# When fp32 weights are cast inside DRAM, and when the first bf16 slabs are written back

**Trace summary.** The page is one execution under the profiler, slowest core; times in us unless marked ns, Lnnn a source line. Parts: engine busy times, 40 slices in busy tenths (PEclk is TensorE's granted clock), DMA queues, the critical chain, the costliest instruction groups (busy, mean ns, idle before and its releaser), DMA issues.

```text
span 4031.6 us, 58280 instructions; the slowest of 8 cores (4018.9 to 4031.6 us)
## 1 busy us (share of the span) xinstructions
PE 3909.3 (97%) x19828; PEld 1933.5 (48%) x19828; DVE 1881.9 (47%) x3295; ACT 1723.0 (43%) x2828; POOL 216.2 (5%) x542
## 2 busy tenths in 40 slices
PE   7898999999999999999999999999999999999998
PEld 3343444444444444444444445544445655456655
DVE  6633753372372463455346337345336353363432
ACT  5413543362362453454445335435335444353332
POOL 0000210010010010000000001001001000010000
PEclk9998999999999999999999999999999999999999
DMA  8598889654454454454455456555455665455565
GB/s 267 178 238 222 204 215 196 187 170 153 149 194 152 152 189 153 146 177 166 155 174 171 152 172 201 173 173 172 153 170 197 201 211 196 151 189 203 199 215 188
DMA packets 184657, 738.17 MB, mean 183 GB/s; under 512 B 22416, under 2 KB 29584, under 8 KB 179344
## 3 DMA queue, kind: packets, MB, share of 16 engines
q1 hardware_dynamic: 182768, 708.74, 53.7%
q0 software_dynamic: 1600, 25.69, 4.3%
HBM read 712.33 MB, written 73.40 MB: 195 GB/s over the span
## 4 chain that ended last, share of the span: by engine, by line
PE 90%; DMA 5%; DVE 2%; issue 1%; ACT 1%; SPq 0%; DVEq 0%; POOL 0%; ACTq 0%; POOLq 0%
PE PS L499 90%; DMA RG<-wbf 2%; DMA wbf<-RG 1%; DMA XR<-wsrc 1%; DMA X<-wsrc 1%; DVE RG L537 0%; DVE X L517 0%; SPq L541 0%; DVE H L517 0%; DVE ARENA L517 0%; DVE XG L528 0%; ACT R L533 0%; ACT R L532 0%; DVE GT L517 0%; ACT SQC L512 0%
## 5 line engine op out<-in xcount | busy, mean ns | idle before, releaser
L499 PE MATMUL PS<-XG,RG 128*128 128x512 bf16 (+3 forms) x12624 | 2506.1, 359 | 37.7 <-DMA RG<-wbf 12.3
L499 PEld LDWEIGHTS PS<-XG,RG 128*128 128x128 bf16 x12624 | 1234.7, 98 | 1275.7 <-issue 58.3
L499 PE MATMUL PS<-ARENA,RG 128*128 128x512 bf16 (+2 forms) x4784 | 974.4, 363 | 0.5 <-DMA RG<-wbf 0.5
L499 PEld LDWEIGHTS PS<-ARENA,RG 128*128 128x128 bf16 x4784 | 468.8, 98 | 486.2 <-issue 5.9
L512 ACT ACTIVATE SQO<-PS 128x512 bf16<-128x512 f32 (+2 forms) x416 | 234.9, 565 | 836.0 <-PE PS L499 821.6
L517 DVE TENSOR_TENSOR SQO<-SQO 128x512 bf16<-128x512 bf16 (+2 forms) x364 | 147.2, 404 | 861.9 <-ACT SQO L512 847.2
L517 DVE TENSOR_TENSOR ARENA<-PS,GT 128x512 bf16<-128x512 f32 (+2 forms) x366 | 237.0, 648 | 553.5 <-PE PS L499 493.6
L512 ACT ACTIVATE GT<-PS 128x512 f32<-128x512 f32 (+2 forms) x384 | 216.1, 565 | 643.2 <-PE PS L499 641.7
L517 DVE TENSOR_TENSOR H<-H,R 128x1024 f32<-128x1024 f32 (+2 forms) x208 | 231.1, 1139 | 90.1 <-ACT R L533 90.1
L512 ACT ACTIVATE H<-PS,CST 128x512 f32<-128x512 f32 (+2 forms) x416 | 269.9, 651 | 7.4 <-PE PS L499 5.1
L537 POOL COPY EC<-GT 128x2 f32<-128x2 f32 x312 | 125.9, 404 | 2427.8 <-DVE GT L517 1822.0
(11 more groups left out here) (108 smaller groups left out, 1702.5 us busy)
## 6 DMA issues: line engine op xcount, KB each, us to landing
RG<-wbf SPq DMA_DIRECT2D x696, 512.0 KB, 3.7
RG<-wbf SPq DMA_DIRECT2D x196, 704.0 KB, 4.7
RG<-wbf SPq DMA_DIRECT2D x104, 768.0 KB, 5.2
y<-X SPq DMA_DIRECT2D x36, 512.0 KB, 7.9
XR<-xin SPq DMA_DIRECT2D x64, 264.0 KB, 5.3
wbf<-RG SPq DMA_DIRECT2D x27, 512.0 KB, 11.8
CB<-wsrc SPq DMA_DIRECT2D x13, 1024.0 KB, 11.6
wbf<-wsrc POOLq DMA_DIRECT2D x26, 512.0 KB, 7.6
```

What stands on the lines that cost most here:

```text
L499: return lambda e: e.matmul(out, lhsT, rhs, start=start, stop=stop)
```

**Timings so far.**

| what | us |
|---|---|
| time, median of 3 | 4032.76 |
| the profiled execution's own time | 4033.18 |
| its span | 4031.6 |
| PE busy | 3909.3 (97%) |
| PE stretch of tile 0's first down projection | 286.98 to 349.02 |

**Task.**

```python
def swiglu(x, w_gate, w_up, w_down):
    hg = jnp.einsum('bsd,df->bsf', x, w_gate)
    hu = jnp.einsum('bsd,df->bsf', x, w_up)
    return jnp.einsum('bsf,fd->bsd', jax.nn.silu(hg) * hu, w_down)

for layer in range(DEPTH):                      # DEPTH = 2
    g = norm_g[layer]
    h = rmsnorm(x, g[0])
    h = mixer_ab(h, ...) if layer == 0 else mixer_c(h, ...)
    x = x + rmsnorm(h, g[1])
    h = swiglu(rmsnorm(x, g[2]), ffn_w_gate[layer], ffn_w_up[layer], ffn_w_down[layer])
    x = x + rmsnorm(h, g[3])
```

**Change tried.** The DRAM casts are enqueued before the lead chunks. Their pace, 22 us until the last direct slab is written back and 8 us after it in the kernel before, becomes 8 us in the lead chunks, 40 in the remaining chunks, 99 in tile 0's down projection and 9 from then on. A direct slab from the first feed-forward slab on (`j >= FF0`) is written back right behind its cast; before, its write-back was issued at the next slab's `acquire` and waited for the last matmul group recorded until then.

```diff
-CAST_PACE = 8.0
...
+        cast_pace = [0.0]
 
         def pace(dt):
             cast_clock[0] += dt
-            if not cast_todo or cast_clock[0] < (CAST_PACE if bWBF[DN0 + 7].w else 22.0):
+            if not cast_todo or cast_clock[0] < cast_pace[0]:
                 return None
...
-        def write_back():
+        def write_back(defer=True):
             while wb_todo:
                 j, dst, ap, pages = wb_todo.pop(0)
                 k = rnext("wb", 4)
                 after = Buf()
-                after.w = P.main_pe
+                after.w = P.main_pe if defer else None
                 dma("sp", dst, ap, f"wb{k}", 256 * SLAB_COLS[j], reads=pages + [after], writes=[bWBF[j], bWBS[k]], cls=0)
...
                 wb_todo.append((j, flat_ap(wbf), ap, pages))
+                if j >= FF0:
+                    write_back(False)
...
         spare = {0: (flat2(Rt), bR), 1: (flat2(VN), flat(bVN))}
+        cast_pace[0] = 8.0
+        cast_todo.extend(range(NDIRECT, NSLAB))
         first = [ffn0_chunk(0, f, acquire(FF0 + f, spare.get(f))) for f in range(LEAD)]
         for f in range(LEAD):
             ffn0_chunk(1, f, first[f])
-        cast_todo.extend(range(NDIRECT, NSLAB))
+        cast_pace[0] = 40.0
         for f in range(LEAD, NFF):
             ffn0_chunk(1, f, ffn0_chunk(0, f))
+        cast_pace[0] = 99.0
         kept = down0(0, Hc1, bHc1)
         load_x(2)
         n1(2)
+        cast_pace[0] = 9.0
         down0(1, have={j: kept[j] for j in range(4, 8)}, order=(7, 6, 5, 4, 0, 1, 2, 3))
```

**Effect.** Run time went down by 0.58%.

The changed kernel takes 0.9942 of the time before (95% interval 0.9924 to 0.996). On the 4033.66 us median of before, now of 6 runs, that is 4010 us, a gain of 23 us (16 to 31). Runs in which one die was over 1% longer at a lower clock are left out of all comparisons; the two of the changed kernel that remain took 4006.51 and 4013.18 us.

A forecast was written before the change was run, and what follows sets the result against it. TensorE was taken to be short of weights up to tile 0's first down projection, with DMA full and ring pages held: 23.0 us idle, 27.4 with the clock. Two thirds, 17 us, off 4032.8 gave 4016 us, range 4004 to 4034.

The forecast's parts named there:

- The ceiling of 27.4 us: Feed-forward chunks and tile 0's first down projection: 23.0 us of TensorE idle time, 27.4 with the lower clock, as the most winnable.
- all that the change can win: The prediction's words for the 27.4 us of that stretch, 0.7% of the span; no gain counted elsewhere.
- The net 17 us: Gain counted on for the whole kernel: 4032.8 - 17 = 4016 us.
- two thirds of the ceiling: Share of the 27.4 us that the prediction counted on winning, put at 17 us.
- the way to the other side: Lead chunks: early copies and immediate write-backs delay staging loads, TensorE waits 10 us and more, down projection stays starved: 4045 us.
- The idle DMA time seen beside the lead chunks: DMA engines only 0.21 and 0.36 busy while the lead chunks ran; five copies were to run there.
- Pages come free earlier: Ring pages held slabs back, through write-backs of 11.79 us and a 17.96 us staging load; immediate write-back frees them earlier.
- The later pace of 9 instead of 8 costs nothing that I see: After tile 0's down projection: the slower last pace of casting copies was given no cost, and no gain.
- About five were expected beside the lead chunks: Copies by the counter: five beside lead chunks, two in the stage's rest instead of four, none in down projection instead of two.
- the full stretch: Feed-forward chunks and tile 0's first down projection, DMA engines 1.01 and 0.92 busy; four copies were to leave it.
- the 30 to 36 us of transfers: Four copies leaving the full stretch would free some 30 to 36 us of transfers, more than the waits there.
- The price of one: One casting copy in the full stretch: 2.36 MB of traffic at the 259 and 329 GB/s seen there.

**Why the prediction was right about the time and wrong about parts of the way.**

**The main cause.** The changed kernel took 0.9942 of the time before, 23 us less, because casting copies were taken out of the remaining chunks and tile 0's first down projection, where the DMA engines were full and TensorE waited for weights: two copies are issued there in place of four. With only the paces of these two stages put back to 22 and all the rest of the change kept, five copies are issued there and the kernel took 0.9993, so the whole gain was gone (eight issues on the DMA queue also changed places there, which was not separated). The two stages became 26.0 us shorter; with the copies moved and the write-backs left deferred they became 15.8 us shorter, so the immediate write-back adds 10.2 there. Of the 21.3 us in the down projection 16 are waits for cast slabs, and most of the rest are matmuls behind such waits that ran at a lower granted clock (eight of them took 3.23 us instead of 1.89). A second part of the gain, some 10 us, came behind the two stages, from the slower last pace. The software queue, which carries the copies, from 200 to 340 us, first in the kernel before, then in the changed one (packets, MB written, share of 16 engines):

```profile
q0 software_dynamic: 240, 3.93, 24.9%
```

```profile
q0 software_dynamic: 96, 1.57, 9.7%
```

**The time, right.** The forecast was 4016 us in a range of 4004 to 4034; measured were 4010. The ceiling of 27.4 us for the stretch ahead of tile 1's down projection held there: chunks and down projection together gave 26.0 us. It was not "all that the change can win". The net 17 us were reached as two thirds of the ceiling (two thirds are 18), and that is not how the 23 us came about. The sum is 26.0 won in the stretch, 9.0 lost ahead of it, 13.4 won behind it and 1.8 lost in the rest: 28.6 us less in the one profiled execution. The loss ahead and the gain behind, both put at nothing, nearly cancel, so that the net came out near the forecast is in part luck.

**That the early copies delay the staging loads of the lead chunks, told as the way to the other side, came true and should have been a term of the sum.** The stage of the lead chunks (matmuls 600 to 820) became 9.0 us longer. With the immediate write-back alone it did not (-0.6 us), with everything but the immediate write-back it did (+13.3 us), and without copies before the lead's end it did not (-0.6 us). The idle DMA time seen beside the lead chunks (shares 0.21 and 0.36) was read as free. It took in the copies, but loads that TensorE soon awaits had to pass through it too. From 140 to 180 us, first the kernel before, then the changed one (queue: packets, MB, share of 16 engines; issues with KB each and median us to landing):

```profile
q1 hardware_dynamic: 757, 3.86, 28.1%
...
XR<-wsrc SPq DMA_DIRECT2D x3, 1024.0 KB, 6.9
wbf<-RG SPq DMA_DIRECT2D x4, 512.0 KB, 3.0
CB<-wsrc SPq DMA_DIRECT2D x1, 1024.0 KB, 6.0
```

```profile
q0 software_dynamic: 192, 3.15, 68.6%
q1 hardware_dynamic: 592, 3.25, 30.9%
...
wbf<-wsrc POOLq DMA_DIRECT2D x4, 768.0 KB, 15.6
wbf<-RG SPq DMA_DIRECT2D x2, 512.0 KB, 28.4
CB<-wsrc SPq DMA_DIRECT2D x1, 1024.0 KB, 30.4
XR<-wsrc SPq DMA_DIRECT2D x1, 1024.0 KB, 32.1
```

The copies (the software queue) take 68.6% of the engines' time, and a staging load beside them lands after 30 to 32 us instead of 6 to 7. A copy lands after 15.6 us, and one was issued every 8.6 to 11.1, so there was always one in flight. The Trainium skill, on the page DMA: Bandwidth & Descriptors, section Rules for kernel authors, says that DMAs issued from different engines run on the same 16 DMA engines. By that, a second queue brings no bandwidth of its own; the trace agrees, since the shares of the two queues add up to 99.5%.

**"Pages come free earlier", the write-back, was given too much.** Put in alone, the immediate write-back gave 0.9996. It cut the waits for cast slabs from 16.0 to 10.4 us, but behind them TensorE then waited up to 8.25 us at a time for slabs read back from DRAM, and 8.1 us were lost there. Left out of the changed kernel it costs 7 us (0.9959 against 0.9942, intervals that overlap), and 7.0 us of waits for cast slabs are back in the down projection. So it shortened its own stages in both cases, by 6.4 us alone and by 10.2 with the copies moved, but a gain in the whole time is seen, if at all, only once the copies are out of the way.

**"The later pace of 9 instead of 8 costs nothing that I see" left out a gain.** With pace 8 put back the kernel took 0.9968: about 10 us of the 23 came from the slower pace. The windows of the kernel before have DMA shares of 0.71 to 1.08 from 460 to 700 us, and its timeline six waits of 0.8 to 4.1 us for read-back slabs between 519 and 723 us: this was there to be read. Two of the six:

```profile
527.36 13.39 PE L499 MATMUL PS<-CB,RG 128*128 128x512 bf16 x48 [4.10 <-DMA RG<-wbf]
...
680.33 5.10 PE L499 MATMUL PS<-XG,RG 128*128 128x512 bf16 x16 [3.29 <-DMA RG<-wbf]
```

With a copy every 10.4 us instead of every 8.6, TensorE is busy for 77.4 us from 600 to 680 us instead of 70.1.

**What the early start is for.** It loses 9 to 13 us in the stage of the lead chunks. But 42 copies must be made before the second layer's slabs are read. With no copy before the lead's end and last pace 8 the kernel took 0.9979, with the early start and the same last pace 0.9968. Pace 9 without the early start cannot be had: slab 78 would be read before it is cast. So the early start pays for its wait of some 12 us and makes room for the slower pace that brings about 10; whether it brings more by itself is open, since the 4 us between the two ratios are within the noise. Whether fewer or later copies beside the lead chunks would save the wait too was not tried.

**Counting the copies.** About five were expected beside the lead chunks, two in the rest of the feed-forward part in place of four, and none in the down projection in place of two. Issued were six, two in place of three, and none in place of one. So two copies left the full stretch and not four, and the 30 to 36 us of transfers that the prediction set against the waits (29 to 36 by its own figures) shrink to 14, two at the 7.0 us found below: this term was twice too large, and the gain of the stretch still came near the ceiling. Counted by the clock, from 200 to 340 us, five copies became two, and the time of the software queue's packets fell from 34.9 to 13.6 us of all 16 engines. The price of one, 2.36 MB at 259 to 329 GB/s or 7 to 9 us, was about right: 7.0 us by that share.

**What to carry to other kernels.**

Background transfers like these, 42 copies that must all be made, have a fixed total, so moving them is worth what the stage they leave was waiting, minus what the stage they enter will wait: price both. A low DMA share does not make a stage a free place: here loads that were soon awaited took about five times as long to land beside the copies. Take the slowest pace that still meets the deadline of the last transfer, and look at the waits for read-backs in the stages behind before calling a pace free.

**What the runs showed of the hardware that was not expected.**

- In the kernel before, the packets of the copies that cast inside DRAM took 7.8 us of all 16 DMA engines per MB written from 140 to 400 us (20.5% of 260 us for 6.82 MB), and 8.9 in the full stretch from 200 to 340 us (24.9% of 140 us for 3.93 MB), where the queue of loads and write-backs took 3.1 us per MB (55.7% of 260 us for 46.92 MB). A copy reads two bytes for each that it writes; per MB read it is 3.9 us.
- Beside four such copies in 40 us, in the changed kernel, transfers of the other queue took 4.7 to 9.5 times as long to land (6.9 to 32.1, 6.0 to 30.4, 3.0 to 28.4 us), although the DMA engines gave 30.9% of their time to that queue, about as much as before (28.1%).
- In three kernels a gain in tile 0's down projection was followed by a loss from matmul 1350 to 2600: with the immediate write-back alone 5.1 and 8.1 us, with no copy inside the down projection as the only change 6.0 and 5.4, and with the copies slowed but started behind the lead chunks, last pace 8, 18.2 and 13.5. One change of a transfer schedule cannot be judged by the stage it was made for.
